# A two-layer decoder step: normalisation totals moved from TensorE to GpSimd, query tiles no longer transposed, attention memory laid out anew and the cache ring of decode loaded at another point

### What is the reference?

```python
def post_norm(x, delta, i, j):
    return layer_norm(ALPHA * x + delta, ln_gain[i, j], ln_bias[i, j])
def half_ffn(x, i, f, j):
    return post_norm(x, 0.5 * swiglu(x, ffn_w_gate[i, f], ffn_w_up[i, f], ffn_w_down[i, f]), i, j)
for i in range(DEPTH):            # 2 layers: 0 is A, 1 is B
    xp, xs = half_ffn(xp, i, 0, 0), half_ffn(xs, i, 0, 0)
    if i % 2 == 0:                # 16 query heads, 4 key/value heads, window 128, sinks
        yp, sp = mixer_a_prompt(xp, ...); ys, ss = mixer_a_sample(xs, cache_a_kv[li], ...)
    else:                         # 3 groups (window, dilation): (128,1) (512,4) (2048,16), 16 heads each
        yp, sps = mixer_b_prompt(xp, ...); ys, sss = mixer_b_sample(xs, (cache_b1, cache_b2, cache_b3), ...)
    xp, xs = post_norm(xp, yp, i, 1), post_norm(xs, ys, i, 1)
    xp, xs = half_ffn(xp, i, 1, 2), half_ffn(xs, i, 1, 2)
```

### What was edited?

The ones-matmuls of the norm are left only for the last chunk of a down phase, the last two of a wo phase, and one for the total of the others. GpSimd forms those totals of `z` and of the squares in two tiles (`sil`), two additions of 128x544 for each chunk. Query units are not transposed; key units of the undilated group are transposed in their last block alone. Layer A's 12 ring tiles have memory of their own and are loaded with its bias; layer B's lie over attention tiles that the last pass no longer reads, and their load waits for the end of that pass. In decode A the key transposes of sequence n+1 come ahead of the value matmuls of n-1.

```diff
-        def decode_regime(s, n, G, kv):
+        def decode_regime(s, n, G, kv, slots):
             r = dict(dec_const["ab".index(n)])
             C = kv // 2
-            r["kv"] = [sb(f"dkv{n}{i}", [P, kv * HD], F32, s) for i in range(KV_SLOTS)]
+            r["kv"] = slots or [sb(f"dkv{n}{i}", [P, kv * HD], F32, s) for i in range(KV_SLOTS)]
+            r["vn"] = sb(f"dvn{n}", [P, kv * HD], F32, s)
+            r["qd"] = [sb(f"dqd{n}{i}", [P, 1044], F32, s) for i in range(2)]
             r["kT"] = [sb(f"dkT{n}{i}", [P, C, P + SAMPLE], F32, s) for i in range(1 + DEC if G > 1 else 2)]
...
+            kv_a = [sb(f"dkva{i}", [P, KV_A * HD], F32, outer) for i in range(KV_SLOTS)]
             with ExitStack() as s:
-                RA = attn_common(s, "a", HEADS)
+                RA = attn_first(s, "a", HEADS)
+                RA["st"] = [sb(f"sta{i}", [P, TOK], F32, s) for i in range(3)]
...
+                DA = decode_regime(s, "a", 1, KV_A, kv_a)
...
+                add0.append(add0[-1] + first - 1)
...
-            def load_decode(layer):
+            def load_ring(layer, first, end):
                 L = LAYER[layer]
-                D, G = L["D"], L["G"]
-                sp.wait_ge(d_zero, 2 * layer + 1)
-                for i, (x, which) in enumerate(L["order"]):
+                for x, which in L["order"][first:end]:
                     if x.prev:
                         sp.wait_ge(*x.prev.done)
-                    sp.dma_start(D["kv"][x.slot][:], cached(layer, x.n, x.g, x.tau, which)).then_inc(d_kv[x.slot], 16)
-                    if i == KV_SLOTS - 1:
-                        sp.wait_ge(d_zero, 2 * layer + 2)
-                        for g in range(G):
-                            sp.dma_start(D["vn"][g * SAMPLE:(g + 1) * SAMPLE, :], kv_d[layer][:, g, 1, :]).then_inc(d_vn, 16)
+                    sp.dma_start(L["D"]["kv"][x.slot][:], cached(layer, x.n, x.g, x.tau, which)).then_inc(d_kv[x.slot], 16)
+            def load_decode(layer):
+                D, G = LAYER[layer]["D"], LAYER[layer]["G"]
+                if layer:
+                    sp.wait_ge(d_zero, 3)
+                    load_ring(1, 0, KV_SLOTS)
+                sp.wait_ge(d_zero, 2 * layer + 2)
+                for g in range(G):
+                    sp.dma_start(D["vn"][g * SAMPLE:(g + 1) * SAMPLE, :], kv_d[layer][:, g, 1, :]).then_inc(d_vn, 16)
+                load_ring(layer, KV_SLOTS, None)
...
                     load_qkv_a(ph, range(2 * RAW))
                     load_bias(pass_a)
+                    load_ring(0, 0, KV_SLOTS)
                     load_qkv_a(ph, range(2 * RAW, ph.units))
...
-            def stats(n, m, hs=(0, 1)):
-                for h in hs:
-                    if m:
-                        pe.wait_ge(z_add[h], KC * n + m + 1)
-                    else:
-                        pe.wait_ge(z0_rdy, n + 1)
-                    pe.matmul(bank[4 + h][:, 0:HALF], ones[:], z[:, m, halves[h]], start=m == 0, stop=m == KC - 1)
-                for h in hs:
-                    pe.wait_ge(sq_rdy, sq_count(n, m, h))
-                    mm = pe.matmul(bank[6 + h][:, 0:HALF], ones[:], sqb[m % 2][:, halves[h]], start=m == 0, stop=m == KC - 1)
+            def sums(n):
+                pe.wait_ge(s_add, add0[n + 1])
+                for h in range(2):
+                    pe.matmul(bank[4 + h][:, 0:HALF], ones[:], sil[0][:, halves[h]], start=True, stop=False)
+                pe.wait_ge(q_add, add0[n + 1])
+                for h in range(2):
+                    mm = pe.matmul(bank[6 + h][:, 0:HALF], ones[:], sil[1][:, halves[h]], start=True, stop=False)
                 mm.then_inc(st_read, 1)
+            def stats(n, m, h):
+                pe.wait_ge(z_add[h], KC * n + m + 1)
+                pe.matmul(bank[4 + h][:, 0:HALF], ones[:], z[:, m, halves[h]], start=False, stop=m == KC - 1)
+                pe.wait_ge(sq_rdy, sq_count(n, m, h))
+                pe.matmul(bank[6 + h][:, 0:HALF], ones[:], sqb[m % 2][:, halves[h]], start=False, stop=m == KC - 1).then_inc(st_read, 1)
...
                     part(i, (0, 1)).then_inc(mm_done, 1)
                     if i == 2:
                         centre(n)
-                    if i == 5:
-                        stats(n, 0)
-                    if i >= 5 and i % 2:
-                        stats(n, (i - 3) // 2)
                 weights_ready(14)
                 acc_ready(ph, n, 7)
                 part(14, (0,))
-                stats(n, 6)
                 weights_ready(15)
                 part(15, (0,)).then_inc(half_done, 1)
+                sums(n)
                 part(14, (1,), range(3))
-                stats(n, 7, (0,))
+                stats(n, 7, 0)
                 part(14, (1,), range(3, FU)).then_inc(mm_done, 1)
                 part(15, (1,)).then_inc(mm_done, 1)
                 if ph.next:
                     first_unit(ph.next, n + 1, range(FIRST_KS))
-                stats(n, 7, (1,))
+                stats(n, 7, 1)
...
-                    if i >= 4:
-                        stats(n, 2 * i - 8)
-                        stats(n, 2 * i - 7)
                 for i in (6, 7):
                     pe.wait_ge(wl_rdy, ph.u0 + i + 5)
                     acc_ready(ph, n, i)
                     mm = part(i, (0,))
-                    if i == 6:
-                        stats(n, 4)
                 mm.then_inc(half_done, 1)
-                stats(n, 5)
+                sums(n)
                 part(6, (1,), range(3))
-                stats(n, 6, (0,))
-                stats(n, 7, (0,))
+                stats(n, 6, 0)
+                stats(n, 7, 0)
                 part(6, (1,), range(3, KC)).then_inc(mm_done, 1)
                 part(7, (1,)).then_inc(mm_done, 1)
-                stats(n, 6, (1,))
+                stats(n, 6, 1)
                 first_unit(ph.next, n + 1, range(FIRST_KS))
-                stats(n, 7, (1,))
-            def tokens_major(R, b):
-                for c in range(NBLK):
+                stats(n, 7, 1)
...
+            def tokens_major(R, b, blocks):
+                for c in blocks:
                     pe.transpose(bank[4 + b][:, c * P:(c + 1) * P], R["st"][b][:, c * P:(c + 1) * P], ident[:])
...
+                def turn(i):
+                    gi, g, kind, p_ = r.items[i]
+                    if kind != "q":
+                        pe.wait_ge(acc_free[i % 2], (ph.t0 + i) // 2 + 3)
+                        pe.wait_ge(tr_free[i % 2], r.fr_before[i])
+                        tokens_major(r.R, i % 2, [NBLK - 1] if kind == "k" and g == 0 else range(NBLK))
...
+                if G == 1:
+                    keys_major(0, 0)
                 for n in range(NS + 1):
                     if n < NS:
-                        for g in range(min(G, 2)):
-                            keys_major(n, g)
                         if G == 1:
                             scores_(n, 0)
+                        else:
+                            keys_major(n, 0)
+                            keys_major(n, 1)
                     if n:
                         probs_by_key(n - 1)
+                    if G == 1 and n + 1 < NS:
+                        keys_major(n + 1, 0)
+                    if n:
                         new_values(n - 1)
                         cached_values(n - 1, 0)
...
                 if m >= 2:
-                    act.wait_ge(st_read, sq_count(n, m - 2))
+                    act.wait_ge(q_add, add0[n] + max(m - 2, 1))
...
+            def sums(n):
+                pool.wait_ge(z0_rdy, n + 1)
+                for m in range(1, add0[n + 1] - add0[n] + 1):
+                    for h in range(2):
+                        pool.wait_ge(z_add[h], KC * n + m + 1)
+                    if m > 1:
+                        pool.wait_ge(s_add, add0[n] + m - 1)
+                    pool.tensor_tensor(sil[0][:], z[:, 0, :] if m == 1 else sil[0][:], z[:, m, :], ALU.add).then_inc(s_add, 1)
+                    pool.wait_ge(sq_rdy, sq_count(n, m))
+                    if m > 1:
+                        pool.wait_ge(q_add, add0[n] + m - 1)
+                    pool.tensor_tensor(sil[1][:], sqb[0][:] if m == 1 else sil[1][:], sqb[m % 2][:], ALU.add).then_inc(q_add, 1)
...
-                if layer == 0:
-                    pool.wait_ge(ot_v, PAIRS)
-                else:
-                    pool.wait_ge(sp_l, 2)
+                ps, prep = L["ps"], PREP * layer
+                pool.wait_ge(pv_done, ps.u0 + ps.units + 2)
                 pool.wait_ge(v_out, r.v_total)
                 for b in range(2):
                     pool.wait_ge(kt_out[b], r.kt_total[b])
                     pool.wait_ge(ss_out[b], r.ss_total[b])
-                prep = PREP * layer
+                if layer == 0:
+                    pool.wait_ge(ot_v, PAIRS)
```

More of the change, by code:

```diff
@@ L169, in build, with attn_first @@
             yout = sb("yout", [P, NBLK + 1, D_MODEL], F32, s)
-        def attn_common(s, n, heads):
+        def attn_first(s, n, heads):
             r = {}
```

(84 more changed lines are left out.)

### What does the profiler show before the change?

The page is one execution under the profiler, slowest core; times in us unless marked ns, Lnnn a source line. Parts: engine busy times, 40 slices in busy tenths (PEclk is TensorE's granted clock), DMA queues, the critical chain, the costliest instruction groups (busy, mean ns, idle before and its releaser), DMA issues. The chain is left out here.

```text
span 2997.0 us, 56379 instructions
## 1 busy us (share of the span) xinstructions
PE 2828.8 (94%) x23010; PEld 2679.9 (89%) x23010; DVE 1051.1 (35%) x1707; ACT 811.0 (27%) x1566; POOL 542.8 (18%) x637
## 2 busy tenths in 40 slices
PE   7999999969999998999998999999987988899998
PEld 6999998738999998999998899889985668899997
DVE  2222224643422224222224432544254433422223
ACT  2222222622222213222212422423242222322212
POOL 3222101001222210222201112111111111222210
PEclk9999999969999999999999999999998999999999
DMA  7776624012566643666532134222417992566641
GB/s 242 249 242 198 210 77 102 17 37 92 189 218 217 200 165 103 225 210 224 196 112 71 58 87 125 69 73 59 123 56 269 396 371 92 173 224 212 220 147 42
DMA packets 460486, 478.74 MB, mean 160 GB/s; under 512 B 55886, under 2 KB 433951, under 8 KB 456120
## 3 DMA queue, kind: packets, MB, share of 16 engines
q1 hardware_dynamic: 454880, 464.85, 46.9%
q0 software_dynamic: 5392, 11.67, 1.3%
q10 hardware_dynamic: 64, 0.08, 0.0%
HBM read 463.55 MB, written 198.59 MB: 221 GB/s over the span
## 5 line engine op out<-in xcount | busy, mean ns | idle before, releaser
L708 PE MATMUL bank<-sb_xh,sb_wl 128*128 128x272 f32 x4416 | 957.5, 293 | 55.2 <-DVE sb_wl L1446 28.6
L712 PE MATMUL bank<-sb_xh,sb_wh 128*128 128x272 f32 x4416 | 943.0, 290 | 0.0
L710 PE MATMUL bank<-sb_xl,sb_wh 128*128 128x272 f32 x4416 | 942.2, 290 | 0.0
L1446 DVE TENSOR_TENSOR sb_wl<-sb_raw,sb_wh 128x1024 fp32r<-128x1024 f32 (+1 forms) x340 | 454.9, 1338 | 998.4 <-ACT sb_wh L1191 990.4
L708 PEld LDWEIGHTS bank<-sb_xh,sb_wl 128*128 128x128 f32 x4416 | 711.2, 191 | 63.5 <-DVE sb_wl L1446 32.1
L710 PEld LDWEIGHTS bank<-sb_xl,sb_wh 128*128 128x128 f32 x4416 | 713.0, 191 | 0.5
L712 PEld LDWEIGHTS bank<-sb_xh,sb_wh 128*128 128x128 f32 x4416 | 708.3, 191 | 0.0
L1191 ACT CAST sb_wh<-sb_raw 128x1024 fp32r<-128x1024 f32 (+1 forms) x340 | 376.4, 1109 | 978.6 <-PE bank L712 963.6
L708 PE MATMUL bank<-sb_hh,sb_wl 128*128 128x272 f32 x1408 | 312.9, 294 | 0.0
L710 PE MATMUL bank<-sb_hl,sb_wh 128*128 128x272 f32 x1408 | 304.9, 287 | 0.0
L712 PE MATMUL bank<-sb_hh,sb_wh 128*128 128x272 f32 x1408 | 304.7, 287 | 0.0
(11 more groups left out here) (241 smaller groups left out, 2277.9 us busy)
## 6 DMA issues: line engine op xcount, KB each, us to landing
out_state_b_s<-in_cache_b_kv SPq DMA_DIRECT2D x176, 704.0 KB, 6.3
sb_dkvb<-in_cache_b_kv SPq DMA_DIRECT2D x144, 512.0 KB, 11.3
sb_raw<-in_ffn_w_gate SPq DMA_DIRECT2D x88, 512.0 KB, 3.9
sb_raw<-in_ffn_w_up SPq DMA_DIRECT2D x88, 512.0 KB, 4.5
sb_raw<-in_ffn_w_down SPq DMA_DIRECT2D x64, 704.0 KB, 4.7
sb_raw<-in_attn_b_w_qkv SPq DMA_DIRECT2D x72, 512.0 KB, 3.7
out_state_b_s<-in_cache_b_kv SPq DMA_DIRECT2D x32, 1016.0 KB, 7.7
out_state_b_s<-in_cache_b_kv SPq DMA_DIRECT2D x44, 176.0 KB
```

The lines of the kernel that those rows point to most:

```text
L708: pe.matmul(acc(s, h), wl[slot][:, k, :], hi(k)[:, halves[h]], start=start and k == 0, stop=False)
L710: pe.matmul(acc(s, h), wh[slot][:, k, :], lo(k)[:, halves[h]], start=False, stop=False)
L712: last = pe.matmul(acc(s, h), wh[slot][:, k, :], hi(k)[:, halves[h]], start=False, stop=end)
L1446: dve.tensor_tensor(wl[j % 2][:, 0:ph.chunks, :], raw[j][:, 0:ph.chunks, :], v.bitcast(F32), ALU.subtract).then_inc(wl_rdy, 1)
```

### What were the times without the change?

| what | value |
|---|---|
| median of 3 runs | 2993.33 us (2984.18 to 2998.54) |
| profiled execution, its own time / its span | 2998.83 us / 2997.0 us |
| PE busy | 2828.8 us (94%) |
| DVE / ACT / POOL busy | 1051.1 (35%) / 811.0 (27%) / 542.8 us (18%) |
| granted TensorE clock, mean | 0.969 |
| POOL two-operand op on 128x544 (L1797), mean | 1624 ns |
| 21.0 us before decode A (606 to 627): PE busy, clock | 7.83 us, 0.71 |
| decode A (627 to 673): PE busy, clock | 35.75 us, 0.50 |
| decode B (2267 to 2472): PE busy | 184.8 us in three stretches |

### Faster or slower?

Run time went down by 3.0%.

The changed kernel takes 2900.28 us (median of 4 runs, 2898.28 to 2902.0) where the kernel before takes 2989.19 us (4 runs, 2984.18 to 2998.54). The ratio is 0.9699, with a 95% interval from 0.9671 to 0.9727: 88.9 us faster by the medians.

What follows compares the result with a forecast made beforehand. TensorE's own work list, busy 94% of the span, was taken to set the pace nearly everywhere, with DMA bounding decode B. Terms 62.5 + 21.7 + 16 + 8 - 2 = 106 us gave 2887 us, range 2864 to 2912 us.

Steps and rivals of the forecast that it cites:

- The argument: Four down and two wo phases: ones-matmuls taken off TensorE's list save 11.0 us per down and 9.2 per wo phase, 62.5 us.
- The step on GpSimd's lateness: Wo phases: GpSimd's additions end within about a microsecond of TensorE asking for the total; 2 us taken off for both.
- The rival: GpSimd's additions delay ScalarE's squares and weight copies, about 3 us per chunk, ending at 3010 us; slower by over 0.5%: 0.02.
- the step that all of them come off the end: Qkv phases: 190 transposes of 0.114 us dropped from query and key units save 21.7 us.
- The step was: DMA sets it: Decode B: bound by DMA, so twelve 512 KB tiles loaded during the prompt's output stage save 16 us.
- Decode A: Decode A: each of eight sequences loses waits of 0.55 and 0.50 us, 8 us; a rising clock would give some more.
- The step that the first scores still wait for GpSimd's preparation: Start of decode A: the first scores still wait for GpSimd's preparation; no size given.

### Why was the prediction right in its sum and wrong in three of its terms?

The forecast was 2887 us, 2864 to 2912 us, against 2900.28 measured: faster, as foreseen, by 88.9 instead of 106 us.

The main cause of the gain is that the normalisation's ones-matmuls left TensorE's list. The argument was that TensorE sets the pace of the projections and that each chunk costs it 1.84 us, so that four down phases lose 11.0 us each and two wo phases 9.2 us each, 62.5 us in all. Measured: the down phases went from 147.5 to 136.5 us, 11.0 each, and wo with the up phase behind it lost 9.9 and 9.3 us, together 63.2 us. With the ones-matmuls alone put back on TensorE the kernel took 2961.07 us, 60.8 us more than the changed kernel, with every down phase at 147.5 us again. That is 68% of the 88.9 us.

The step on GpSimd's lateness was cautious: 2 us for both wo phases. In a wo phase the ten additions of 128x544 took 1.34 to 2.35 us each, 15.5 us together, where ten of about 1.6 had been assumed from another operation of two operands. The last ended 0.6 us before TensorE reached the squares' total, and nothing was lost. In a down phase the additions of the squares took 2.74 us beside VectorE's weight splits; the forecast had no such term, and the room there, 16.6 us from one chunk to the next, covered it. The rival, that ScalarE's squares would wait for GpSimd and hold its weight copies up, did not come: the last down phase has 136.55 us of TensorE work in 136.60 us.

The transposes were rightly priced, but the step that all of them come off the end failed. I took 190 transposes of 0.114 us as 21.7 us off the end. A query unit does run in 6.01 instead of 6.57 us where TensorE sets the pace. But layer B's four qkv phases lost 12.0 us of the 16.4, and layer A's grew by 1.0 us where 5.2 were to go. The two long phases of layer B lost 4.4 us each, of 4.6; the difference arose in three other places. At the head of a phase that follows a norm, TensorE waits for weights anyway, and the transposes of the first units had filled part of that wait: in layer B's first phase the wait before the third unit grew from 1.55 to 2.79 us, the granted clock was 0.50 from 1564.2 to 1567.6 us just behind it, and the phase lost 0.8 us of 3.6. Layer B's third phase lost 2.3 us of 3.6; a wait of 1.15 us for weights that was not there before stands in its middle. And in layer A the early cache tiles, which the forecast had taken for free, stand in the load queue ahead of the weights of the ninth unit. Their issue takes 14.32 us, TensorE idles 3.01 us and then runs at a lowered clock. With the tiles issued behind the weights instead, the stall was gone and the phase took 85.6 instead of 91.1 us; other traces with the tiles in front show 87.2 to 90.8 us, so this term varies.

Decode B was misread. The step was: DMA sets it, as its share is 1.02 and the chain shows waits of 10.39 us, so twelve tiles loaded early save 16 us. The very stretch with that share had TensorE busy for 62.16 of its 66.00 us: a transfer on the chain had been taken for a wait of TensorE. With half of the bytes of 132 tiles left out, the DMA share fell from 0.95 to 0.56 and decode B lost only 5.0 of 198.9 us; its TensorE work is 183 to 184 us either way. TensorE had sat idle ahead of tiles for 15.4 us in all. Of these 9.89 us were one gap ahead of the first tile, where 5.66 us remain because VectorE's split of the prompt's output then comes last; 6.0 us remain ahead of other tiles. Of the gain at the start, 3.2 us went back: the small fetch of the softmax totals, which the outputs wait for, took 5.24 us beside the twelve tiles and 2.04 us with the tiles held back. Holding them back alone made the stage 239.3 instead of 236.3 us; as it took 236.3 to 239.1 us in traces with the tiles early, their load is worth some 3 us at most, not 16.

Decode A gave 20.1 us instead of 8. The forecast took off two waits per sequence, 0.55 and 0.50 us, and named the clock without putting it into the sum. The waits shrank nearly as foreseen: 0.28 us is left in most sequences. The larger part came from the clock. Before, the granted clock was 0.50 through all 44.6 us of decode A's matmuls; after, it was 0.50 up to 624 us and 0.99 from 625 us on, and the matmuls took 27.7 us. With the old order of the key transposes alone put back the clock rose too, at about 642 us, and the matmuls took 40.1 us. At full clock a sequence took 3.62 us in the old order and 2.48 us in the new one, and 5.52 us in the old order at half clock. So per sequence the clock is worth 1.90 us and the order 1.14 us. The order also brought the rise forward by some 17 us; why the clock never rose in the profiled run of before stays open. "TensorE: Matmul & The Clock Gate" of the Trainium skill, under "Part 1: The HAM clock gate", says that the slow state is the default and that activity releases it. The earlier rise after a denser start agrees. The step that the first scores still wait for GpSimd's preparation held: they started 22.8 us after the last attention matmul before and 23.0 us after, so loading layer A's tiles early gained nothing there.

So the forecast came within its range partly by luck, because its errors partly cancelled: 11 us too much for the transposes and 13 for decode B, against 12 too little for decode A and 3 for the norms. Of the 106 us, 97 appear in the stages of the two profiled runs; the medians lie only 88.9 us apart, as the profiled run of before, 2998.83 us, was some 10 us over its median. Where those 10 us lie was not traced, so a stage's difference, decode A's above all, may be smaller in a usual run.

### What carries over to other kernels?

Where an engine is busy for all of a stretch, as TensorE was in the down phases (147.40 of 147.40 us), work moved off it shortens the stretch by about its own length (10.8 us for 11.0 us of matmuls), as long as the helper's last result arrives before it is asked for; look at the helper's timeline at that one point. Work that fills a wait for something else is worth nothing when it goes. Do not take the length of a DMA piece on the chain for time lost: read the engine's idle time in its groups and its busy time in the stretch, since a stretch can show DMA and TensorE nearly full at once. Then cut the work of one of them and see whether the stretch moves: here half of the bytes moved 198.9 us by 5.0. A load that is moved early has a place in a queue: ask which weights stand behind it, and which small fetch shares the engines with it.

### What did the hardware show that was not expected?

- Decode A in its old order, with TensorE busy for some 80% of the time, ran at half clock for all its 44.6 us in the kernel before. With the same order in the otherwise changed kernel, it left half clock after 27 us. Each is one trace, and the reason stays open.
- In the dense qkv phase of layer A, idle gaps of 2.50 to 3.01 us in four traces were followed within 1 us by a stretch at half clock (0.56 in the 2.70 us behind the gap of 3.01 us); in the trace with a gap of 0.59 us there, the clock stayed at 1.00.
- VectorE and GpSimd slowed each other down. In the last down phase VectorE's 42 instructions took 41.36 us, against 37.61 us with the additions gone. It cost nothing here, as TensorE was busy for 136.55 of 136.60 us. "SBUF — State Buffer" of the Trainium skill, under "SBUF: two separate sides", says that a VectorE operation with two SBUF inputs and a GpSimd operation lock each other out of a shared port. The trace agrees: VectorE's weight splits, which read two SBUF tiles, took 28.20 us for 15 after and 24.45 us before. Where one started under an addition it took 2.38 instead of 1.62 us, and the addition that followed took 2.74 instead of 1.35 us.
- Twelve loads of 128 KB took the issuing queue 14.32 us behind the bias loads, and 6.16 us where eight loads of weights, which took 19.83 us, came between. In the first order the same eight took 10.38 us. So the twenty loads took 25 to 26 us of the queue in either order, and the ones that came first took more of it. Why is not shown.
